# Every other unit of w_down issued from ScalarE's DMA queue

### What is the reference?

```python
h = rmsnorm(x, g_mix_pre[i])
z = h @ w_in[i]                                  # 1024 x 2048
u, q, k, v = jnp.split(z, ...)
y_pool = rmsnorm(pool_mixer(u, w_pool[i], pool_scale[i]), g_pool_out[i])
y_attn = rmsnorm(moba_attention(q, k, v, rel_bias), g_attn_out[i])
mix = jnp.concatenate([y_pool, y_attn], axis=-1) @ w_out[i]
x = x + rmsnorm(mix, g_mix_post[i])
h = rmsnorm(x, g_mlp_pre[i])
ff = jnp.square(jax.nn.relu(h @ w_up[i])) @ w_down[i]   # 1024 x 4096, 4096 x 1024
x = x + rmsnorm(ff, g_mlp_post[i])
```

### What was edited?

Units 33, 35, 37, 39 and 41 are left out of SyncE's loop. ScalarE issues them instead, each behind the same wait for its place: the first three after its last copy ahead of the MLP's ReLU, the other two between the second and the third ReLU group. Places, sizes and the semaphores that tell of the landing stay.

```diff
+BY_ACT = (33, 35, 37, 39, 41)
...
             for u in range(U_DIRECT, UNITS):
+                if u in BY_ACT:
+                    continue
                 place, free = direct(u)
                 sp.wait_ge(*free)
...
+            def unit_by_act(u):
+
+                place, free = direct(u)
+                act.wait_ge(*free)
+                act.dma_start(place.rearrange("p (c n) -> p c n", n=D), unit_source(u)).then_inc(
+                    direct_in[u - U_DIRECT], 16)
...
-            for g in range(NGROUP):
-                relu_op(g)
+            for u in BY_ACT[0:3]:
+                unit_by_act(u)
+            relu_op(0)
+            relu_op(1)
+            for u in BY_ACT[3:]:
+                unit_by_act(u)
+            relu_op(2)
+            relu_op(3)
```

### Where does the old version spend its time?

How to read it: one execution, slowest core, us unless ns; L and a number is a source line. 1 busy time by engine, 2 the same in 40 slices (tenths; PEclk the granted TensorE clock), 3 DMA queues, 4 the chain that set the end, 5 groups by cost and what they waited for, 6 DMA issues and landing times.

```text
span 163.2 us, 2237 instructions; the slowest of 8 cores (162.0 to 163.2 us)
## 1 busy us (share of the span) xinstructions
PE 147.8 (91%) x885; PEld 68.6 (42%) x885; DVE 74.3 (46%) x100; ACT 72.4 (44%) x96; POOL 17.6 (11%) x44
## 2 busy tenths in 40 slices
PE   6999999999999999999998989999999999766640
PEld 2289344344446444633554655555334333121110
DVE  0027999889042877869456764931202000000021
ACT  3396989855468465494929494050023000000010
POOL 6247000030300010100001204200000000000010
PEclk9999999999999999999999999999999999999996
DMA  3999999999999999999998999999999999999602
GB/s 124 253 303 321 345 342 349 347 301 333 306 297 279 399 328 309 318 349 337 346 331 321 317 289 311 317 327 353 313 359 325 357 353 341 323 355 302 228 0 64
DMA packets 8849, 49.70 MB, mean 305 GB/s; under 512 B 1042, under 2 KB 1699, under 8 KB 3848
## 3 DMA queue, kind: packets, MB, share of 16 engines
q1 hardware_dynamic: 8540, 49.02, 90.7%
q0 software_dynamic: 160, 0.40, 1.2%
q10 hardware_dynamic: 140, 0.15, 0.3%
HBM read 49.29 MB, written 0.27 MB: 304 GB/s over the span
## 4 chain that ended last, share of the span: by engine, by line
PE 49%; issue 36%; DMA 4%; ACT 3%; POOL 2%; DVE 2%; POOLq 0%; SPq 0%; DVEq 0%
PE bank L850 13%; PE bank L883 11%; DMA x_tok<-in_x_dram 4%; PE bank L937 4%; PE bank L866 4%; PE bank L816 2%; PE bank L891 2%; PE bank L860 2%; PE bank L823 2%; PE bank L1020 2%; POOL stat L435 2%; PE bank L827 1%; ACT split L482 1%; PE bank L892 1%; PE bank L921 1%
## 5 line engine op out<-in xcount | busy, mean ns | idle before, releaser
L642 DVE SCALAR_TENSOR_TENSOR split<-raw,stat,split 128x1024 f16<-128x1024 f32 (+1 forms) x12 | 21.6, 1816 | 5.2 <-ACT split L482 5.2
L1058 PE MATMUL bank<-split,hT 128*64 128x512 f32 x88 | 20.1, 597 | 3.9 <-DMA split<-in_w_down_dram 3.9
L850 PE MATMUL bank<-hT,split 128*128 128x512 f16 x96 | 22.0, 379 | 0.4 <-DVE split L633 0.4
L883 PE MATMUL bank<-split,hT 128*128 128x512 f16 x96 | 21.9, 379 | 0.0
L633 DVE SCALAR_TENSOR_TENSOR split<-raw,stat,split 128x1024 f16<-128x1024 f32 (+1 forms) x17 | 19.9, 1216 | 1.3 <-ACT split L472 1.3
L472 ACT ACTIVATE split<-raw,stat 128x1024 f16<-128x1024 f32 (+1 forms) x17 | 17.7, 1090 | 3.9 <-DMA raw<-in_w_in_dram 3.8
L482 ACT ACTIVATE split<-raw,stat 128x1024 f16<-128x1024 f32 (+1 forms) x14 | 19.1, 1385 | 0.0
L435 POOL TENSOR_TENSOR stat<-stat 128x1 f32<-128x1 f32 x6 | 6.3, 1056 | 108.9 <-DVE stat L666 108.9
L507 ACT ACTIVATE prob<-bank 128x512 f32<-128x512 f32 x1 | 0.6, 597 | 32.8 <-PE bank L1058 32.8
L797 DVE TENSOR_TENSOR mgg<-bank,rows 128x512 f32<-128x512 f32 x1 | 0.7, 692 | 30.8 <-ACT prob L507 30.8
L850 PEld LDWEIGHTS bank<-hT,split 128*128 128x128 f16 x96 | 9.2, 98 | 12.3 <-issue 1.8
(11 more groups left out here) (136 smaller groups left out, 165.4 us busy)
## 6 DMA issues: line engine op xcount, KB each, us to landing
raw<-in_w_up_dram SPq DMA_DIRECT2D x13, 1024.0 KB, 14.6
split<-in_w_down_dram SPq DMA_DIRECT2D x11, 1024.0 KB, 23.5
raw<-in_w_in_dram SPq DMA_DIRECT2D x8, 1024.0 KB, 13.1
split<-in_w_out_dram SPq DMA_DIRECT2D x4, 1024.0 KB, 19.0
raw<-in_w_down_dram SPq DMA_DIRECT2D x3, 1024.0 KB, 9.8
x_tok<-in_x_dram SPq DMA_DIRECT2D x4, 512.0 KB, 7.0
x_tok<-in_w_up_dram SPq DMA_DIRECT2D x2, 1024.0 KB, 12.1
split<-in_w_up_dram SPq DMA_DIRECT2D x1, 1024.0 KB, 13.8
```

Source lines behind the costliest of these rows:

```text
L642: nc.vector.scalar_tensor_tensor(out=to[:, 1, part], in0=raw_slot(u)[:, part], scalar=g_up_ws[:, c:c + 1], in1=to[:, 0, part], op0=ALU.mul ...
L850: ins = nc.tensor.matmul(score_bank(p)[:], in_chunk(S_K, w, c)[:, p * P:(p + 1) * P], hT[:, a, c, :], start=c == 0 and n == 0, stop=c == K ...
L883: ins = nc.tensor.matmul(v_bank(t)[:], hT[:, a, c, t * P:(t + 1) * P], in_chunk(S_V, w, c), start=c == 0 and n == 0, stop=c == KC - 1 and ...
L1058: ins = nc.tensor.matmul(ff_bank[h * TOK:(h + 1) * TOK, :], aT[:, c, :], direct(u)[0][:, place:place + HALF], start=c == 0, stop=u == UNIT ...
```

### How long did it take before?

| what | value |
|---|---|
| median of 3 runs | 165.72 us (164.88 to 168.52) |
| the profiled execution | 165.01 us, span 163.2 us |
| TensorE busy | 147.8 us (91%) |
| VectorE, ScalarE busy | 74.3 us, 72.4 us |
| SyncE's queue (q1) | 49.02 MB, 90.7% of 16 engines |
| ScalarE's queue (q10) | 0.15 MB, 0.3% |
| last matmuls of w_down | begin at 156.0 us; the square of their result begins at 156.66 us |

### What happened to the run time?

Slower: a run takes 2.2% more time than it did.

| what | before | with the change |
|---|---|---|
| median | 165.44 us | 169.58 us |
| ratio | | 1.0216, interval 1.0132 to 1.0300 |
| the profiled execution | 165.01 us, span 163.2 us | 168.09 us, span 166.3 us |
| spans of the 8 cores | 162.0 to 163.2 us | 162.4 to 166.3 us |

The medians are those of six runs each, before and with the change taken together. In some executions the cores of a die run at a lower clock and end later (one of the kernel before took 185.25 us, with a granted clock of 0.82 on two cores); the ratios and intervals leave such runs out and the medians hold them all, so a ratio is not the quotient of two medians. The kernel became slower, by about 2.2%. The cores, which had ended within 1.2 us of each other, now lie up to 3.9 us apart.

What follows compares the result with a forecast made beforehand. The prediction took the full transfer engines to set the end before, and TensorE from unit 32 on with the change. TensorE's later end, less early starts and fuller engines, gave about +0.7 us: 166.4 us, within 163.8 us to 169.2 us.

Steps and rivals of the forecast that it cites:

- The bytes stay, the rate stays: Transfers up to the last landing: no traffic goes away, so the last landing stays around 153 us to 154 us.
- Even sharing, and which units come late: Two queues share the engines evenly to about 131 us; units 28 to 30 land near 118, 125, 131 us, 32 near 137.
- TensorE is the limit from unit 32 on: Late w_down: odd units are already present, two units cost 3.07 us of transfer, so TensorE sets the pace.
- Twelve units at 1.72 to 1.9 us: TensorE's last 12 units in w_down, at that time each, end near 157.5 us to 159.6 us, against 156.6 us before.
- The sum of +0.7 us: Whole kernel: the later end of TensorE's last matmul, less early starts and fuller engines, with the tail unchanged: about +0.7 us.
- early starts and fuller engines: Gains taken off the later end of TensorE's matmuls to reach about +0.7 us; neither was given its own size.
- The strongest way to slower: End of w_down: SyncE's queue gets under half, three units remain after the last landing, 5.7 us, 171.5 us; over 2% slower: 0.17.

### Why was the prediction right about the order and wrong about its price?

The prediction said 166.4 us, within 163.8 to 169.2 us, with three chances in four for no change beyond 2%. Measured were 169.58 us against 165.44 us, a ratio of 1.0216 (1.0132 to 1.0300). The median lies just above the range, and 165.44 us x 1.0216 = 169.0 us just inside it; the change is past the 2%, though its interval reaches below. Measured again later, it had a ratio of 1.0152 (1.0103 to 1.0201).

The main cause of the slowdown is TensorE's clock after a wait that the new order of landing makes. The five odd units overtake units 28 to 32, TensorE sits idle for units that it needs next, its granted clock falls from 1.00 to 0.50, and the pile of units that has landed meanwhile is worked off too slowly at first. With the change alone the ratio was 1.0152; with the same change and TensorE's wait filled with matmuls without use, the clock stayed at 1.00 and the ratio was 1.0050 (1.0011 to 1.0089), side by side on one chip. So about 1.0 of 1.5 points is the clock, 170.51 - 168.95 = 1.56 us by the medians. The traces give the same size: on average over the eight cores unit 32 began at 138.1 us in both kernels, and the ten units from there took 18.9 us with the change and 17.5 us with the wait filled. The other 0.5 points, 168.39 us x 0.005 = 0.8 us (0.6 us by the medians), are left when the clock is held. They are put down to the late landing; no run separates from it what the filling itself may have cost on the four cores where TensorE did not wait for unit 32 after it.

- **The bytes stay, the rate stays: right.** It was said that no traffic goes away and that the last landing stays. With both queues at work the rate was 365 and 324 GB/s in the two stretches of 5 us from 130 us on, against 357 and 331 GB/s before. In the traces of one chip the transfers end at the same place: from 156 to 157 us the share of the DMA engines is at most 0.07 on the eight cores of the kernel before and at most 0.14 with the change. The Trainium skill says in "DMA: Bandwidth & Descriptors", section "Issuing engines are not separate DMA queues", that transfers begun by different engines run on the same 16 DMA engines and interleave. The trace agrees: units of the two queues landed in turn, 33 at 114.4 us and 28 at 115.4 us, though 28 had been issued at 94.4 us and 33 at 101.8 us.
- **Even sharing, and which units come late: right in the main.** Landings near 118, 125 and 131 us were forecast for units 28, 29 and 30, and 137 us for unit 32. On the slowest core they were 115.4, 121.9, 127.9 and 138.3 us, the first three some 3 us early, although this core was 2.02 us late. So the wait came a unit later than forecast there: unit 30 was just in time, and TensorE waited 3.90 us for unit 31 and 1.13 us for unit 32.
- **TensorE is the limit from unit 32 on: right.** After unit 32 it never waited again on the slowest core, and from 155 to 160 us the share of the DMA engines was 0.12. On one other core it still waited 1.37 us for unit 34.
- **Twelve units at 1.72 to 1.9 us: the step that failed.** It took the pace of TensorE at full clock for a stretch that follows a wait. Ten of the twelve units took 18.25 us and 20.24 us on two cores with the change, and 17.39 us with the wait filled; unit 31, ahead of them, took 3.68 us in place of 1.94 us. The sum of +0.7 us had no term for this, which by the medians is worth 1.6 us. The upper price of 1.9 us a unit makes 22.8 us for the twelve, and in the later trace of the change they stayed under it on six of eight cores; that is luck, as 1.9 us is the length of one unit at full clock.
- **The sum of +0.7 us: close to what was left once the clock was held, in part by luck.** Left were 0.6 to 0.8 us. But an end between 157.5 and 159.6 us in place of 156.6 us is +0.9 to +3.0 us, and the prediction came down to +0.7 us by taking off early starts and fuller engines without a number for either. The rates above show no fuller engines, and no run prices an early start.
- **The missing term is the lower clock after a wait.** After waits of 3.26 us and 3.44 us a unit took 3.68 us at a granted clock of 0.50, where it takes 1.94 us at 1.00. The Trainium skill, "TensorE: Matmul & The Clock Gate", section "HAM oscillation — how this bites in real kernels", tells of a wait for data after which TensorE starts its next piece of work at the lower clock. The trace agrees with it.
- **The strongest way to slower did not happen.** It was that SyncE's queue gets less than half, so that three units are left after the last landing. The landings in turn show even sharing. Three units after the last wait did appear when the five units were issued only once unit 31 had landed: unit 41 came last, and that kernel had a ratio of 1.0255.

The second queue is not the cause by itself. With two of the five units in it the ratio was 1.0017 (0.9972 to 1.0061). And with the five units moved ahead of units 30 to 32 in SyncE's one queue the ratio was 1.0050 (1.0014 to 1.0085): late units cost that without any second queue. There the clock fell to 0.50 too, but in one wait of about 6 us; units 30 and 31 then ran together and slowly, and the ten units from unit 32 on took at most 17.57 us. With the second queue units 30, 31 and 32 landed 5.8 and 4.6 us apart on the slowest core of its first trace, TensorE waited ahead of more than one of them, and the low clock reached into the ten units (18.9 us on average in the later trace).

What stays open: why the change lost 2.2% in one measurement and 1.5% in another. The intervals overlap, and the filled wait was timed only beside the second. In the first trace 2.02 us of the slowest core's time had been lost ahead of the change. Nor was the landing order of the change (30 ahead of 39, 32 ahead of 41) run in one queue, so it is not shown whether that order alone would cost the 1.5%.

### What carries over to other kernels?

Here the transfer engines were already full (a share of about 1.0), and the second DMA queue gave no bandwidth. It gave away the order in which things land: a unit needed later can delay one needed now, here by up to as many transfers as the other queue held. Before splitting a stream, compare that delay with the slack of each unit at its use: here two units (an estimate of 2 x 3.07 = 6.1 us, at 342 GB/s) fitted into the slack and cost nothing that could be measured, five did not. When a stall of several microseconds comes out of such a sum, price the work behind it at TensorE's lower clock, and ask whether the slow work is hidden by a later wait.

### What did the runs show that was not expected?

A low mean clock is no measure of loss. The changed kernel and the one-queue order have the same mean granted clock, 0.970 over all cores of the runs behind the ratios on one chip, yet ratios of 1.0152 and 1.0050. In the one queue the slow stretch lay ahead of one more landing, for which TensorE still had to wait on five of eight cores (0.68 us on the slowest), and there it cost nothing; in two queues it ran into the backlog, and the ten units took 18.9 us on average in place of 17.5 us.

Extra work made a kernel faster: 30 matmuls without use ahead of three units took the changed kernel from 170.51 to 168.95 us. And the level differs between measurements: the kernel before took 165.44 us in the first and 168.17 and 168.39 us on the two chips of the experiments, which is why times are compared only within one measurement.
